# The tail of a mixer layer: output projection by token tile, norm folded into the router, experts chosen in two halves

### Which function is being tuned?

```python
for l in range(2):
    cat = attend(x)                                # (512, 1024)
    x = x + g1 * (cat @ w_out[l])
    h = rms_norm(x, ffn_norm[l]) * (1 + sc2) + sh2
    scores = sigmoid(h @ router_w)                 # (512, 32)
    sel = scores + router_b
    best = argmax(top_k(sel.reshape(512, 4, 8), 2)[0].sum(-1))   # best group of 8 experts
    e1, e2 = top_k(sel of the best group, 2)       # two experts per token
    gw = scores[e1, e2] / (scores[e1] + scores[e2])
    y = sum over the two experts of gw * ((silu(h @ w1[e]) * (h @ w3[e])) @ w2[e])
    x = x + g2 * y
```

### What does the change do?

- The output projection goes by token tile (`TAIL`): all four pieces of `w_out` are held at once (two of them where w1 of the first expert was loaded early, so that load now comes behind the projection). The transposes and logits of one tile stand between the projection's products of later tiles.
- The raw rows of x are transposed, without the norm and the modulation. The router's weights are multiplied by A2 (`rwA`), B2's part becomes a constant vector (`cv`), and the norm's scale is applied to each tile's logits. A logit tile has `hT` as the stationary operand and 32 moving columns.
- The experts are chosen in two halves of 256 tokens, and the ranks are added up in two parts in one bank.
- A token's place in its block is taken from its rank ahead of the table of blocks (`over`), its one-hot has 64 columns in place of 128, and the slot matmuls run twice, into the lower and the upper half of the partitions. The gate weights are worked out behind that.
- The first three gathers read indices that VectorE wrote, with no GpSimd copy and no register offset.

```diff
-LAST_Y = [("y", 0), ("y", 1), ("y", 2), ("x", 0), ("y", 3), ("x", 1), ("x", 2), ("x", 3)]
+TAIL = [("y", 0, 0, 4), ("cv",), ("y", 1, 0, 4), ("x", 0), ("y", 2, 0, 2), ("lg", 0), ("x", 1), ("y", 2, 2, 4), ("lg", 1),
+        ("y", 3, 0, 2), ("x", 2), ("y", 3, 2, 3), ("lg", 2), ("y", 3, 3, 4), ("x", 3), ("lg", 3)]
...
     taken, seen = {}, {"a": 0, "d": 0}
 
     side = {("kn", i): 6 + i % 2 for i in range(4)}
...
-        log_T = pool_a[:, 6528:6656]
+        rwA, rwB = (pool_a[:, a:a + 256].rearrange("p (k n) -> p k n", k=KD) for a in (6144, 6400))
+        rwB_sum, cvec = acc[:, 0:NE], acc[:, NE:2 * NE]
...
-        oslot = rt_at(0, 8 * P).rearrange("p (j n) -> p j n", j=8)
+        oslot = rt_at(11 * P, 8 * SLOTS).rearrange("p (j n) -> p j n", j=8)
...
         ada_in = [sig(f"ada_in{i}", 32 * (8 if i < 2 else 4)) for i in range(4)]
         bias_zero = sig("bias_zero", 1)
...
                 def wo_piece(m):
-                    sp.dma_start(ada_w[m % 2], w_out_v[l][:, :, m * 256:(m + 1) * 256]).then_inc(wo_in[m % 2].s, 16)
+                    sp.dma_start(wo_w[m], w_out_v[l][:, :, m * 256:(m + 1) * 256]).then_inc(wo_in[m].s, 16)
                 for m in range(2):
                     sp.wait_ge(ada_used.s, ada_used.at(l, ADA_PIECES - 1 + m))
                     wo_piece(m)
...
                 load_w1(1, l * NE + 1), load_w3(1, l * NE + 1), load_w2(1, l * NE + 1)
...
-                load_w3(0, l * NE)
-                sp.wait_ge(tile_ready.s, tile_ready.at(l, index[("log_T",)] + 1))
+                pass_on(sp)
+                load_w1(0, l * NE), load_w3(0, l * NE)
+                sp.wait_ge(dve_took.s, dve_took.at(l, taken[("lg", TT - 1)][1]))
+                pass_on(sp)
                 load_w1(2, l * NE + 2)
                 for i in range(2):
                     sp.wait_ge(xn_stored[i].s, xn_stored[i].at(l, 32))
+                pass_on(sp)
...
-                    pe.wait_ge(xn_done.s, xn_done.at(l, 4 * (which - 1) + tt + 1))
+                    if which == 1:
+                        pe.wait_ge(xn_done.s, xn_done.at(l, tt + 1))
+                    else:
+                        pe.wait_ge(x_mid.s, x_mid.at(l, tt + 1))
...
+                            rows = xn[0][tt] if which == 1 else x_sb[:, tt, :]
+                            src = rows.rearrange("p (n k) -> p k n", k=KD)[:, 4 * h + k, :]
...
-                for m in range(4):
-                    pe.wait_ge(wo_in[m % 2].s, wo_in[m % 2].at(l, 16 * (m // 2 + 1)))
-                    for kind, tt in LAST_Y if m == 3 else [("y", t) for t in range(TT)]:
-                        if kind == "y":
-                            token_tile(("y", m, tt), ada_w[m % 2], lambda k: cat[:, k, tt * P:(tt + 1) * P])
-                        else:
-                            norm_transposes(2, tt)
-                hT_ready(2)
-
-                out = free_bank(pe, l, ("log_T",))
-                for k in range(KD):
-                    for tt in range(TT):
-                        last = mm(out[tt * NE:(tt + 1) * NE, 0:P], rw_sb[:, k, :], hT[:, k, tt * P:(tt + 1) * P],
-                                  k == 0, k == KD - 1)
-                last.then_inc(tile_ready.s, 1)
-                out = free_bank(pe, l, ("logits",))
-                pe.wait_ge(act_took.s, act_took.at(l, taken[("log_T",)][1]))
-                nc.tensor.transpose(out[:, 0:P], log_T, ident[:, :]).then_inc(tile_ready.s, 1)
...
-                for tt in range(TT):
-                    o = out[:, tt * NE:(tt + 1) * NE]
-                    mm(o, before[:, :], mask[:, tt * NE:(tt + 1) * NE], True, tt == 0)
-                    for t2 in range(tt):
-                        mm(o, ones[:, :], mask[:, t2 * NE:(t2 + 1) * NE], False, t2 == tt - 1)
-                for tt in range(TT):
-                    last = mm(out[0:NE, 160:161], mask[:, tt * NE:(tt + 1) * NE], ones[:, 0:1], tt == 0, tt == TT - 1)
-                last.then_inc(tile_ready.s, 1)
...
+                def ranks(half):
+
+                    out = bank_of(("rank",))
+                    pe.wait_ge(mask_done.s, mask_done.at(l, half + 1))
+                    at = 64 * half
+                    mm(out[:, at:at + 64], before[:, :], mask[:, at:at + 64], half == 0, half == 1)
+                    mm(out[:, at + 32:at + 64], ones[:, :], mask[:, at:at + 32], False, True)
+                    if half == 0:
+                        mm(out[:, 64:128], ones[:, :], R["first"][:, 0:64], False, False)
+                    for tt in (2 * half, 2 * half + 1):
+                        last = mm(out[0:NE, 160:161], mask[:, tt * NE:(tt + 1) * NE], ones[:, 0:1], False, tt == TT - 1)
+                    return last
...
+                for kind, *at in TAIL:
+                    if kind == "y":
+                        for m in range(at[1], at[2]):
+                            pe.wait_ge(wo_in[m].s, wo_in[m].at(l, 16))
+                            token_tile(("y", m, at[0]), wo_w[m], lambda k: cat[:, k, at[0] * P:(at[0] + 1) * P])
+                    elif kind == "cv":
+                        out = free_bank(pe, l, ("cv",))
+                        pe.wait_ge(cv_in.s, cv_in.at(l, 1))
+                        mm(out[:, 0:NE], ones[:, :], rwB_sum, True, True).then_inc(tile_ready.s, 1)
+                    elif kind == "x":
+                        norm_transposes(2, at[0])
+                        if at[0] == TT - 1:
+                            ranks(0)
+                    else:
+                        out = free_bank(pe, l, ("lg", at[0]))
+                        hT_ready(2, at[0])
+                        for k in range(KD):
+                            last = mm(out[:, 0:NE], hT[:, k, at[0] * P:(at[0] + 1) * P], rwA[:, k, :],
+                                      k == 0, k == KD - 1)
+                        last.then_inc(tile_ready.s, 1)
+
+                ranks(1).then_inc(tile_ready.s, 1)
...
-                    last = mm(out[:, 0:NBLK], oslot[:, j, :], oblk[:, j, :], j == 0, j == 7)
+                    last = mm(out[0:SLOTS, 0:NBLK], oslot[:, j, :], oblk[:, j, :], j == 0, j == 7)
+                last.then_inc(tile_ready.s, 1)
+                out = free_bank(pe, l, ("slot2",))
+                for j in range(8):
+                    last = mm(out[SLOTS:P, 0:NBLK], oslot[:, j, :], oblk[:, j, :], j == 0, j == 7)
                 last.then_inc(tile_ready.s, 1)
...
-                norm(2)
-                b = tile(("log_T",))
-                F(log_T, b[:, 0:P], ACT.Copy).then_inc(act_took.s, 1)
-                b = tile(("logits",))
-                F(R["score"], b[:, 0:128], ACT.Exp, scale=-1.0).then_inc(route_exp.s, 1)
+                squares_of(2, 0), root_of(2, 0), take_x(0)
+                squares_of(2, 1), root_of(2, 1), store_rows(0), take_x(1)
+                squares_of(2, 2), root_of(2, 2), store_rows(1)
+                score_exp(0)
+                take_x(2), store_rows(2)
+                squares_of(2, 3), take_x(3), root_of(2, 3)
+                score_exp(1)
+                store_rows(3)
...
-                for m in range(3):
-                    for tt in range(TT):
-                        add_y(m, tt)
-                add_y(3, 0), add_y(3, 1), add_y(3, 2)
-                scaled(2, 0)
-                shift_tile(2, 0)
-                add_y(3, 3)
-                scaled(2, 1), scaled(2, 2)
-                shift_tile(2, 1)
-                scaled(2, 3)
-                shift_tile(2, 2), shift_tile(2, 3)
...
+                def take_x(tt):
+                    b = tile(("x", 2, tt, 1))
+                    V.tensor_copy(hT[:, 4:8, tt * P:(tt + 1) * P], b[:, :].rearrange("p (k n) -> p k n", k=4)
...
+                    V.scalar_tensor_tensor(out=score[:, tt * NE:(tt + 1) * NE], in0=b[:, 0:NE],
+                                           scalar=rstd[:, 4 + tt:5 + tt], in1=cvec, op0=ALU.mult, op1=ALU.add
+                                           ).then_inc(dve_took.s, 1)
+
+                def choose(half):
+
+                    at = slice(64 * half, 64 * half + 64)
...
+                    step(V.tensor_scalar(score[:, at], score[:, at], 1.0, None, ALU.add))
+                    step(V.reciprocal(score[:, at], score[:, at]))
+                    step(V.tensor_tensor(te(sel[:, at]), te(score[:, at]), again(rb_sb[:, :], 2), ALU.add))
...
+                    step(V.tensor_reduce(m1, v4(sel, half), AX, ALU.max))
+                    first_of(v4(sel, half), m1, EG, order8, v4(oh1, half), v4(tmp, half))
+                    step(V.scalar_tensor_tensor(out=sel2[:, at], in0=oh1[:, at], scalar=NEG, in1=sel[:, at],
...
+                    V.tensor_tensor(v4(pick1, half), v4(oh1, half), rep(gh, EG), ALU.mult)
+                    step(V.tensor_tensor(v4(pick2, half), v4(oh2, half), rep(gh, EG), ALU.mult))
+                    last = V.tensor_tensor(mask[:, at], pick1[:, at], pick2[:, at], ALU.add)
+                    if half == 0:
+                        step(last)
```

(220 more changed lines are left out.)

117 lines of the change are left out of this document (51 added, 66 removed).

### Where does the old version spend its time?

One profiled execution on the slowest core, in us unless ns is written; L12 is line 12 of the kernel. 1 busy time (PEld: TensorE's weight loads), 2 busy tenths in 40 slices (PEclk: granted clock), 3 DMA queues, 4 the chain that ended last, 5 costly groups with the idle time before them and its releaser, 6 DMA issues.

```text
span 1938.4 us, 29951 instructions
## 1 busy us (share of the span) xinstructions
PE 1608.2 (83%) x9962; PEld 969.7 (50%) x9962; DVE 932.4 (48%) x1825; ACT 323.6 (17%) x690; POOL 288.0 (15%) x402
## 2 busy tenths in 40 slices
PE   2899997947998878997749999887498799998873
PEld 1375545834554445554425654576354455554441
DVE  3866856253443333443377494833534334443324
ACT  2243326020000000000032333522000000000000
POOL 0013220001111111221100141300112111111110
PEclk9999998967999999999979999999599999999997
DMA  8951440643999999999488226244289999999994
GB/s 252 313 181 57 140 154 28 255 174 139 401 401 407 408 410 404 375 410 406 181 284 273 77 64 198 87 196 183 81 336 404 405 406 395 406 409 408 410 397 198
DMA packets 150930, 538.59 MB, mean 278 GB/s; under 512 B 16942, under 2 KB 109342, under 8 KB 117566
## 3 DMA queue, kind: packets, MB, share of 16 engines
q1 hardware_dynamic: 135440, 514.17, 69.0%
q0 software_dynamic: 11520, 16.82, 2.6%
q10 hardware_dynamic: 3888, 6.61, 1.0%
HBM read 533.34 MB, written 25.20 MB: 288 GB/s over the span
## 4 chain that ended last, share of the span: by engine, by line
PE 47%; DMA 31%; DVE 8%; issue 6%; SPq 5%; ACT 2%; DVEq 0%; POOL 0%; POOLq 0%; ACTq 0%
PE bank L577 43%; DMA ring<-w 17%; DMA pool_b<-w 7%; DMA pool_b<-b_ada 2%; PE bank L869 2%; DMA pool_a<-xn_rows,tok_now 2%; DMA y_rows<-pool_a,row_now 2%; DVE low L1267 2%; SPq L443 1%; PE bank L891 1%; SPq L427 1%; ACT pool_a L1149 1%; SPq L428 1%; DMA pool_a<-y_rows 1%; DVE ring L1446 1%
## 5 line engine op out<-in xcount | busy, mean ns | idle before, releaser
L577 PE MATMUL bank<-ring,pool_a 128*64 128x256 f32 (+2 forms) x3968 | 555.6, 443 | 110.7 <-DMA ring<-w 66.2
L577 PEld LDWEIGHTS bank<-ring,pool_a 128*64 128x64 f32 (+1 forms) x3968 | 295.0, 143 | 349.4 <-issue 187.0
L1706 DVE TENSOR_SCALAR pool_a<-pool_a 128x256 f32<-128x256 f32 x72 | 21.2, 294 | 590.8 <-ACT pool_a L1178 590.8
L577 PE MATMUL bank<-hT,ring 128*128 128x512 f32 (+1 forms) x672 | 297.6, 598 | 3.7 <-DVE hT L1319 3.4
L577 PEld LDWEIGHTS bank<-hT,ring 128*128 128x128 f32 (+1 forms) x672 | 124.4, 188 | 160.6 <-issue 156.2
L1178 ACT ACTIVATE pool_a<-bank 128x256 f32<-128x256 f32 x72 | 27.6, 383 | 1038.6 <-PE bank L577 1038.6
L577 PE MATMUL bank<-ring,hT 128*128 128x256 f32 x768 | 168.6, 380 | 1.9 <-ACT hT L1163 1.9
L577 PEld LDWEIGHTS bank<-ring,hT 128*128 128x128 f32 x768 | 145.0, 190 | 25.7 <-issue 6.4
L1707 DVE RECIPROCAL pool_a<-pool_a 128x256 f32<-128x256 f32 x72 | 126.2, 1753 | 2.5
L1719 DVE TENSOR_TENSOR pool_a<-bank,g_bc 64x512 f32<-64x512 f32 x144 | 99.2, 689 | 37.1 <-PE bank L577 32.8
L577 PE MATMUL bank<-hT,pool_a 128*64 128x256 f32 x768 | 91.2, 391 | 21.5 <-DMA hT<-w 21.5
(11 more groups left out here) (272 smaller groups left out, 1555.0 us busy)
## 6 DMA issues: line engine op xcount, KB each, us to landing
ring<-w SPq DMA_DIRECT2D x129, 2048.0 KB, 26.3
pool_b<-w SPq DMA_DIRECT2D x22, 2048.0 KB, 25.6
hT<-w SPq DMA_DIRECT2D x22, 2048.0 KB, 21.1
low<-w SPq DMA_DIRECT2D x22, 2048.0 KB, 23.0
ring<-w_ada SPq DMA_DIRECT2D x40, 1024.0 KB, 12.2
ring<-w_in SPq DMA_DIRECT2D x24, 1024.0 KB, 5.9
pool_b<-w_ada SPq DMA_DIRECT2D x16, 1024.0 KB
ring<-w_out SPq DMA_DIRECT2D x8, 1024.0 KB, 10.5
```

What stands on the lines that cost most here:

```text
L577: return nc.tensor.matmul(out, lhsT, rhs, start=start, stop=stop, skip_group_check=True)
L1706: own(V.tensor_scalar(e1, e1, 1.0, None, ALU.add), t, 2)
```

### How fast was the old version?

| what | value |
|---|---|
| time, median of 3 (lowest to highest) | 1942.98 us (1938.66 to 1943.87) |
| profiled execution: its time, its span | 1940.22 us, 1938.4 us |
| PE, DVE, ACT, POOL busy | 83%, 48%, 17%, 15% of the span |
| transfers of the weight queue | 514.17 MB, 69.0% of 16 engines' span |
| chain that ended last | PE 47%, DMA 31%, DVE 8%, issue 6% |
| layer 0: first out-projection matmul, first `up` matmul | 337.33 us, 449.57 us |
| layer 1: the same | 1279.86 us, 1392.03 us |
| layer 0: last out-projection product added, mask of chosen experts ends | 396.64 us, 417.51 us |
| a VectorE operation of the choice, 128 columns and 16 columns | 0.29 us, 0.17 us |

### What did the forecast say?

The prediction took one serial chain, from the last out-projection tile to the first expert matmul, to bind the kernel, with weight transfers binding behind it. Its terms summed to 8 us per layer, 16 in all, giving 1927 us, range 1918 to 1937.

### What happened to the run time?

Change in run time: -1.4%.

The changed kernel takes 1917.95 us (median of 6 runs, 1913.50 to 1925.39) against 1943.71 us for the kernel before beside it: a ratio of 0.9863, interval 0.9837 to 0.9889, or 22 to 32 us less. The direction was as forecast; the forecast time was 1927 us, and the measured median lies 0.05 us under the lower end of its range.

What follows compares the result with a forecast made beforehand.

Steps and rivals of the forecast that it cites:

- This mechanism: Weight transfers stand nearly still until the first `up`, so what the chain loses ahead of it the layer loses, twice.
- the mask of chosen experts: Ahead of the ranks: the mask is ready about 1.5 us earlier, between 3.5 earlier and 1 later.
- logits and transposes delay the last projection tile: Ahead of the last projection tile: three logit tiles add 6 to 9 us, transposes 2.3; about 1.5 of stalls go.
- what stands behind that tile shrinks: Last projection tile to mask: one tile's work and a half-width choice take about 12 us in place of 21.9.
- Ranks, places and one-hots: Ranks to slot matmuls: second-half ranks save 3.7 us; rank copies and one-hot off the chain, place found earlier, save 2.5.
- Slots and gathers: Slots to first `up`: slot matmuls twice 2 us against 3.64, gathers 2.5 faster but hidden behind `routed`; about minus 0.3.
- The feared side: Low-clock logits and first-half choice delay projection adds, first expert's w1 and w3 arrive after `routed`: 1950 us; slower, chance 0.04.

### Why the forecast had the direction and not the size

- **The main cause of the 26 us.** The serial chain from the first projection matmul to the first expert matmul fell from 112.2 to 99.9 us in either layer, and the program pays for it in full: the spans differ by 25.5 us, and the two stretches by 24.6. With 60 dependent operations (12.7 us) put into the chain of the changed kernel, the time came back to 1.0022 times that of the kernel before. The reason that the trace gives is the load of the next expert's weights, which waits for the first expert matmuls (issued 0.4 to 0.7 us behind their end in both kernels); behind it the transfers are the bound, with a DMA share of 1.01 before and after, so nothing is caught up. This mechanism is the one that was forecast; only the size of the chain's gain was off.
- **The step that was mis-sized.** The forecast added up 8 us per layer, and the chain lost 12.3. It let the mask of chosen experts come 1.5 us earlier per layer, 3.5 at most; it came 5.0 us earlier in layer 0 and 5.3 us in layer 1. Two terms made it up: logits and transposes delay the last projection tile (forecast about 8.3 us, measured 5.4), and what stands behind that tile shrinks (forecast 9.9, measured 10.4 to 10.7). The first was too dear because a logit tile was priced at 2 to 3 us, from rank matmuls whose 0.18 us per record had been measured at a granted clock of 0.50 (1.2 GHz). Between projection tiles TensorE does not idle, the clock is 1.00 (2.4 GHz), and a tile takes 1.87 us; with three tiles done twice, a second pass at that clock added 1.79 us, so that three tiles are about 5.4 us and not 6 to 9. A set of transposes took 0.9 us there and not 1.15.
- **What that price is at the other clock.** With choice and ranks in one piece, TensorE idles 0.79 us ahead of the last logit tile, and the tile takes 3.44 us at a mean clock of 0.54; in the changed kernel the first half's ranks fill that pause, and it takes 1.97 us. The Trainium skill, page "TensorE: Matmul & The Clock Gate", section on the HAM clock gate, says that the low clock is the default and activity lifts it; this pair of rows agrees. The fall of the clock with no pause, told at the end, does not follow from that alone.
- **Ranks, places and one-hots: right.** The second half's ranks take 1.38 us in place of 4.97, and from the ranks to the slot matmuls the chain lost 6.1 us against a forecast of 6.2. With choice and ranks undone alone the stretch grew by 6.3 us and the kernel took 0.9940 times the time before, so the halves carry about half of the 12.3 us per layer, 1.5 us of it by the clock of the last logit tile. The rest is left to the projection's new order, the folded norm, the places found ahead of the table of blocks and the slots; no run undid these one by one.
- **Slots and gathers: right, with a small term missing.** The forecast let the last signal of the routing, `routed`, come 0.3 us earlier, with two sets of slot matmuls at 2 us each. They take 3.25 us together, so it comes 1 us earlier. The direct gathers are hidden behind it, as forecast: with GpSimd's copies put back alone, the stretch stayed within 0.2 us.
- **A term that was left out.** The first expert matmuls themselves got faster, 8.68 us in place of 9.30 in layer 0 (granted clock 0.82 in place of 0.76) and 8.57 in place of 9.11 in layer 1: 1.2 us together. That the change does this is not shown: the same matmuls took 8.46 to 9.98 us in the four other kernels made from the changed one, at granted clocks of 0.84 down to 0.71.
- **The feared side did not come.** Projection adds were not held up by the first half's choice: the last one came 63.78 us behind the first projection matmul with the first half's choice ahead of it and with the choice in one piece behind it. The first expert's weights, loaded later, were there in time: at the first expert matmul the chain names VectorE's last write and no transfer.
- **What stays open.** In layer 0 the expert stage, from its first matmul to the read of its results, took 519.5 us before and 521.7 us after, and 520.5 to 524.7 us in the four other kernels made from the changed one; some 250 us into it the weights moved at 383 GB/s in place of 393. It gives back about 2 us. Its cause was not tried, and one profile of each kernel does not settle it.

### What carries over to other kernels?

Where a serial chain stands between two stages and the second one is bound by transfers that wait for its first result, measure the chain's length and expect the program to change by about that much: here 24.6 us of chain were 25.5 us of span, and 25.5 us put back were 30.3. Price a small matmul by rows at the clock of the place it is moved to: the same tile cost 1.9 us between dense tiles and 3.4 us behind a pause of 0.8 us. Small work moved into such a pause can keep the clock up for what follows.

### What was not expected of the hardware?

The granted clock fell although TensorE, by its records, had no pause: with the logit tiles done twice, in layer 0 3.6 us of matmuls with 32 moving columns each, back to back behind 36 us of dense work, were followed by a stretch at 0.50 in which the next transposes took 1.77 us in place of 0.96, and the projection tiles behind the next logits ran at 0.80. With a single pass of 1.87 us between the same tiles the clock stayed at 1.00. It does not happen each time: the clock fell at two of the three doubled tiles of layer 0 and at one of the three of layer 1. One profile shows this, and its cause stays open.
